# Turning queries two heads to a block and splitting them after the turn, keys' parts turned once

**Trace summary.** How to read it: one execution, slowest core, us unless ns; L and a number is a source line. 1 busy time by engine, 2 the same in 40 slices (tenths; PEclk the granted TensorE clock), 3 DMA queues, 4 the chain that set the end, 5 groups by cost and what they waited for, 6 DMA issues and landing times.

```text
span 1538.0 us, 22348 instructions
## 1 busy us (share of the span) xinstructions
PE 1503.4 (98%) x8943; PEld 1242.6 (81%) x8943; DVE 747.9 (49%) x1431; ACT 467.3 (30%) x1035; POOL 644.6 (42%) x573
## 2 busy tenths in 40 slices
PE   8999999999999999999999999999999999999997
PEld 6798788886788887888878977889768888878886
DVE  5596710656423335622497584126570137371257
ACT  1246710145410123411144485002571003242010
POOL 3461045720245453155773400556204554423662
PEclk9999999999999999999999999999999999999999
DMA  9420012317222222124431100223301222211421
GB/s 337 116 78 29 1 55 83 100 59 245 83 69 82 69 69 76 27 71 178 133 118 42 51 23 10 74 77 92 108 31 55 82 70 68 69 49 55 165 82 69
DMA packets 80486, 128.69 MB, mean 84 GB/s; under 512 B 16444, under 2 KB 29184, under 8 KB 80384
## 3 DMA queue, kind: packets, MB, share of 16 engines
q1 hardware_dynamic: 78144, 122.03, 25.7%
q10 hardware_dynamic: 2240, 5.24, 0.9%
HBM read 120.96 MB, written 6.30 MB: 83 GB/s over the span
## 4 chain that ended last, share of the span: by engine, by line
PE 85%; DVE 8%; ACT 2%; issue 2%; POOL 2%; DMA 0%; POOLq 0%; DVEq 0%; ACTq 0%
PE pb L1058 58%; PE pb L1203 6%; PE pb L1329 4%; PE pb L1278 3%; PE pb L1083 3%; PE pb L1246 2%; PE pb L1002 2%; PE pb L1253 1%; PE pb L1508 1%; DVE ks L2172 1%; PE pb L1373 1%; DVE xh L2677 1%; DVE pr L2334 1%; PE pb L1231 0%; DVE xh L2694 0%
## 5 line engine op out<-in xcount | busy, mean ns | idle before, releaser
L1058 PE MATMUL pb<-wsp,act_T 128*128 128x512 f32 x3048 | 713.2, 391 | 4.8 <-POOL wsp L884 2.2
L1058 PEld LDWEIGHTS pb<-wsp,act_T 128*128 128x128 f32 x3048 | 568.0, 188 | 129.3 <-issue 7.1
L881 POOL CAST wsp<-raw 128x1024 fp32r<-128x1024 f32 x128 | 136.3, 1065 | 667.5 <-PE pb L1058 578.5
L884 POOL TENSOR_TENSOR wsp<-raw,wsp 128x512 fp32r<-128x512 f32 x268 | 361.5, 1370 | 10.3
L1058 PE MATMUL pb<-wsp,yT 128*128 128x512 f32 x720 | 165.7, 389 | 0.0
L1058 PEld LDWEIGHTS pb<-wsp,yT 128*128 128x128 f32 x720 | 135.0, 188 | 27.9
L2646 DVE SCALAR_TENSOR_TENSOR mt<-tg,pb 128x512 f32<-128x512 f32 x40 | 27.4, 685 | 216.6 <-PE pb L1058 215.8
L1937 ACT ACTIVATE tg<-pb 128x512 f32<-128x512 f32 x60 | 36.0, 600 | 275.8 <-PE pb L1058 275.8
L1278 PE MATMUL pb<-ident,pr 128*128 128x128 f32 x480 | 73.5, 274 | 3.3 <-ACT pT L1820 2.3
L2646 DVE SCALAR_TENSOR_TENSOR merged<-tg,pb 128x512 f32<-128x512 f32 x20 | 13.8, 688 | 119.9 <-PE pb L1058 119.9
L2334 DVE TENSOR_SCALAR pr<-pr,rden 128x640 f32<-128x640 f32 (+2 forms) x128 | 69.0, 539 | 4.6
(11 more groups left out here) (305 smaller groups left out, 1958.7 us busy)
## 6 DMA issues: line engine op xcount, KB each, us to landing
raw<-in_w_in SPq DMA_DIRECT2D x112, 512.0 KB, 3.6
raw<-in_w_mod SPq DMA_DIRECT2D x32, 512.0 KB, 4.6
raw<-in_w_branch SPq DMA_DIRECT2D x24, 512.0 KB, 3.6
raw<-in_w_out SPq DMA_DIRECT2D x16, 512.0 KB, 3.6
stage<-in_w_mod SPq DMA_DIRECT2D x28, 256.0 KB, 7.4
raw<-in_w_in SPq DMA_DIRECT2D x16, 256.0 KB, 5.0
xh<-in_x_sample SPq DMA_DIRECT2D x6, 512.0 KB, 5.8
out<-xh ACTq DMA_DIRECT2D x5, 512.0 KB, 3.1
```

The source lines that it names most:

```text
L881: pool.tensor_copy(hi, raw[:, p % 3, :, 0:width]).then_inc(raw_hi, 1)
L884: ins = pool.tensor_tensor(lo[:, j, :], raw[:, p % 3, j, 0:width], hi[:, j, :].bitcast(F32), ALU.subtract)
L1058: mm = pe.matmul(dst, lhs(a, k, t), w[:, wa, j, 0:width], start=(k == 0 and n == 0), stop=(i == count - 1 and j == 1 and n == 2))
```

**Timings so far.**

- time of the runs, median of 3: 1540.68 us
- time of the profiled execution, and its span: 1540.21 us, 1538.0 us
- TensorE busy: 1503.4 us (98%)
- VectorE / ScalarE / GpSimd busy: 747.9 / 467.3 / 644.6 us
- granted TensorE clock: 0.998
- chain that ended last: TensorE 85%, VectorE 8%, ScalarE 2%, issue 2%, GpSimd 2%
- TensorE's turns in the chain, L1083: 3%

**Computes.**

```python
qa = apply_rope(rms_norm(q_heads(qa, ATT_KV, ATT_GROUP), qk_gain[0]), cos, sin)
ka = apply_rope(rms_norm(kv_heads(ka, ATT_KV), qk_gain[1]), cos, sin)
k_all = jnp.concatenate([ka, ck_a.astype(ka.dtype)], axis=2)
ya = merge_heads(attend_blocks(qa, k_all, v_all, None))
...
qw = apply_rope(q_heads(qw, WIN_KV, WIN_GROUP), cos, sin)
kw = apply_rope(kv_heads(kw, WIN_KV), cos, sin)
yw = merge_heads(attend_band(qw, kw, vw, ck_w.astype(kw.dtype), cv_w.astype(vw.dtype), sink))
```

**Patch.** The queries' rounding (L1650) and subtraction in token layout go. TensorE turns `tokq` unsplit, two heads to a block, so a tile has 4 blocks and one PSUM bank where it had 8 and two. ScalarE then copies each half of the partitions, rounding, to its place in `qT` (two instructions of 64 partitions), and VectorE subtracts from PSUM into the other half (two of 64 partitions); this subtraction, not the copy, now hands on the tile and frees the bank. Keys are rounded and subtracted once and turned as 2 blocks a tile where it had 4; ScalarE copies each part to both halves of `kT` (four instructions of 64 partitions). VectorE's subtractions of queries (`q_lo`) are moved: those of tiles 2 and 3 stand behind the last two gates of `z`, ahead of the first maximum, and the context tile's stands in the third step of the attention loop.

```diff
-        tokq = at("tokq", [P, T, NH, 2, HD], F32, y_at)
+        tokq = at("tokq", [P, T, 2, NH, HD], F32, y_at)
...
-                        psum.take((br, what, t), *((b,) if what == "kT" else (b, b + 1)))
+                        psum.take((br, what, t), b)
...
                             pe.wait_ge(k_ready[l], bi * (T + 1) + t + 1)
-                            transpose_blocks((br, "kT", t), lambda i: ks[:, t, i // 2, i % 2, :, :]
-                                             .rearrange("p a d -> p (a d)"), 2 * KV)
+                            transpose_blocks((br, "kT", t), lambda v: ks[:, t, v, :, :].rearrange("p a d -> p (a d)"), KV)
                         else:
-                            pe.wait_ge(q_ready[l], bi * T + t + 1)
-                            transpose_blocks((br, "qT", t),
-                                             lambda i: tokq[:, t, i, :, :].rearrange("p a d -> p (a d)"), NH)
+                            if br == "C" and t == LT:
+                                wait_done(pe, (br, "q", t))
+                            else:
+                                pe.wait_ge(pre_done[l], bi * T + t + 1)
+                            transpose_blocks((br, "qT", t), lambda j: tokq[:, t, 0, 2 * j:2 * j + 2, :]
+                                             .rearrange("p a d -> p (a d)"), NH // 2)
...
                         wait_full(act, (br, what, t))
                         if what == "kT":
-                            act.copy(kT[:, :, :, tile_cols(SLOT[t])].rearrange("p v a q -> p (v a) q"),
-                                     bank((br, "kT", t)).rearrange("p (v q) -> p v q", v=4))\
-                                .then_inc(*done((br, "kT", t)))
+                            src = bank((br, "kT", t))[:, 0:KV * P].rearrange("p (v q) -> p v q", v=KV)
+                            for a in range(2):
+                                for e in range(2):
+                                    ins = act.copy(kT[e * HD:(e + 1) * HD, :, a, tile_cols(SLOT[t])],
+                                                   src[a * HD:(a + 1) * HD])
+                            ins.then_inc(*done((br, "kT", t)))
                         else:
-                            act.copy(qT[:, :, tile_cols(t)], pair((br, "qT", t), P)).then_inc(*done((br, "qT", t)))
+                            src = bank((br, "qT", t)).rearrange("p (j q) -> p j q", q=P)
+                            for e in range(2):
+                                half = slice(e * HD, (e + 1) * HD)
+                                ins = act.copy(qT[half, e::2, tile_cols(t)], src[half])
+                            ins.then_inc(q_hi[l], 1)
...
                 def q_lo(br, t):
                     bi, _ = branch(br)
                     dve.wait_ge(q_hi[here[0]], bi * T + t + 1)
-                    dve.tensor_tensor(tokq[:, t, :, 1, :], tokq[:, t, :, 1, :], tokq[:, t, :, 0, :],
-                                      ALU.subtract).then_inc(q_ready[here[0]], 1)
+                    src = bank((br, "qT", t)).rearrange("p (j q) -> p j q", q=P)
+                    for e in range(2):
+                        half, other = (slice(a * HD, (a + 1) * HD) for a in (e, 1 - e))
+                        ins = dve.tensor_tensor(qT[other, e::2, tile_cols(t)], src[half],
+                                                qT[half, e::2, tile_cols(t)].bitcast(F32), ALU.subtract)
+                    ins.then_inc(*done((br, "qT", t)))
...
                         q_path(br, 0)
                         q_path(br, 1)
-                        q_lo(br, 0)
                         q_path(br, 2)
-                        q_lo(br, 1)
                         gate_z(0)
                         q_path(br, 3)
-                        q_lo(br, 2)
                         gate_z(1)
                         q_path(br, 4)
-                        q_lo(br, 3)
-                        q_lo(br, 4)
+                        q_lo(br, 0)
+                        q_lo(br, 1)
                     gate_z(2)
+                    q_lo(br, 2)
                     gate_z(3)
+                    q_lo(br, 3)
...
                             normalise(s - 1)
+                        if s == 2:
+                            q_lo(br, LT)
                         if s == NL:
                             maximum_context()
```

More of the change, by code:

```diff
@@ L312, in plan_layer @@
                 if s == 1:
-                    psum.take((br, "qT", LT), *((6, 7) if br == "A" else (4, 5)))
+                    psum.take((br, "qT", LT), 7 if br == "A" else 5)
                 if s == NL:
@@ L505, in trunk_kernel @@
         pT = at("pT", [P, 2, T, 4, P], F32, arena + 23040)
-        ks = at("ks", [P, T + 1, KV, 2, 2, HD], F32, arena + 79360)
+        ks = at("ks", [P, T + 1, KV, 2, HD], F32, arena + 79360)
         edges = at("edges", [P, 6, P], BF16, arena + 87552)
@@ L578, in trunk_kernel @@
         q_hi = each("q_hi")
-        q_ready = each("q_ready")
         k_hi = each("k_hi")
@@ L1639, in of_q @@
                     wait_full(act, (br, "q", t))
-                    act.mul(tokq[:, t, :, 1, :], bank((br, "q", t)).rearrange("p (h d) -> p h d", h=NH),
+                    act.mul(tokq[:, t, 0, :, :], bank((br, "q", t)).rearrange("p (h d) -> p h d", h=NH),
                             1.0 if br == "A" else SCALE).then_inc(*done((br, "q", t)))
[L1644 to L1650, removed]
                 if l == 0:
@@ L1684, in k_rounded @@
                             src = kv_of[:, t, 0, :] if t < T else cached[:, bi, 0, :]
-                            act.copy(ks[:, t, :, 0, :, :].bitcast(F32R),
-                                     src.rearrange("p (v d) -> p v d", v=KV).unsqueeze(2)
-                                     .to_broadcast([P, KV, 2, HD])).then_inc(k_hi[l], 1)
+                            act.copy(ks[:, t, :, 0, :].bitcast(F32R), src.rearrange("p (v d) -> p v d", v=KV))\
+                                .then_inc(k_hi[l], 1)
                     def turned(what, t):
@@ L1719, in attention @@
                             turned("kT", t)
-                        q_rounded(br, 4)
                         turned("kT", 5)
@@ L1734, in attention @@
                         hi_part(3)
-                        q_rounded(br, 0)
                         turned("kT", 0)
-                        q_rounded(br, 1)
                         turned("kT", 1)
@@ L1741, in attention @@
                         turned("kT", 3)
-                        q_rounded(br, 2)
                         turned("kT", 4)
@@ L1746, in attention @@
                         turned("qT", 0)
-                        q_rounded(br, 3)
                         turned("qT", 1)
-                        q_rounded(br, 4)
                         gate_tanh(2)
@@ L1994, in _ @@
                     of_q("A", 2)
-                    q_rounded("A", 0)
-                    q_rounded("A", 1)
                     of_kv(3)
@@ L2000, in _ @@
                     hi_piece(z)
-                    q_rounded("A", 2)
                     of_q("A", 3)
@@ L2007, in _ @@
                     hi_piece(z + 3)
-                    q_rounded("A", 3)
         @block.vector
@@ L2170, in k_lo @@
                         src = (kv_of[:, t, 0, :] if t < T else cached[:, bi, 0, :]).rearrange("p (v d) -> p v d", v=KV)
[L2171 to L2174, removed]
+                        dve.tensor_tensor(ks[:, t, :, 1, :], src, ks[:, t, :, 0, :], ALU.subtract)\
+                            .then_inc(k_ready[here[0]], 1)
                 def q_squares(t):
@@ L2179, in q_squares @@
                         dve.wait_ge(pre_done[here[0]], t)
-                    q = tokq[:, t, :, 1, :]
+                    q = tokq[:, t, 0, :, :]
                     step(dve.tensor_tensor(rtmp[:, 0:512].rearrange("p (h d) -> p h d", h=NH), q, q, ALU.mult))
@@ L2782, in _ @@
                     remainder(3)
-                    q_lo("A", 0)
                     q_path("A", 1)
@@ L2787, in _ @@
                     remainder(4)
-                    q_lo("A", 1)
                     q_path("A", 2)
-                    q_lo("A", 2)
                     q_squares(3)
```

**Estimate beforehand.** TensorE was taken to bound the kernel, with the queries' turns on its chain. -13.9 (turns) + 8 (starts) + 1 (layer 1's bank) - 1 (no rounding wait) = about -6 us, 1534.7 us; range 1527 to 1542 us.

**After the run.** Run time stayed within half a per cent, up by 0.32%.

The changed kernel takes 1545.22 us (median of 7 runs, 1543.95 to 1547.19) against 1540.68 us, a ratio of 1.0032 with a 95% interval of 1.0022 to 1.0042. It is 4.5 us slower; 6 us less were forecast. The page of the changed kernel: span, busy time, chain by engine.

What follows compares the result with a forecast made beforehand.

Steps and rivals of the forecast that it cites:

- what bounds the kernel and what a block is worth: Gate projection: TensorE bounds the kernel, busy 98% of the span; a block turned is worth 0.109 us of the chain.
- all 128 blocks off the path, 13.9 us: Four sections: dropping 80 blocks of queries and 48 of keys takes 128 x 0.109 = 13.9 us off TensorE's path.
- the 1 us that queries give back as their turns no longer wait for a rounding: Turns of queries: they no longer wait for a rounding beforehand, which gives back some 1 us.
- with part of that hidden I count 2 us a section: Start of each attention loop: subtractions of tile 3 and the context tile cost 2 us a section, 8 us in four.
- 1.8 us for tile 3 and 1.4 for the context tile: Attention loop's start: first maximum some 1.8 us later; context tile's subtraction puts up to 1.4 us into the third step.
- the 1 us counted for layer 1: Layer 1: tiles 2 and 3 turn into one bank and must wait for a subtraction, costing 1 us.
- the strongest way to the other side: Every loop start loses all 3.2 us of both subtractions, VectorE catches up later: some 18 us, 1545 us; chance of slower 0.10.
- The rival of the clock: Loop starts: TensorE's clock, falling after the gaps, is the price; raised with the experiments, no chance given.

**Why the prediction was wrong.**

**The main cause.** The time went into VectorE's queue at the start of each attention loop. There the subtraction of query tile 3 stands ahead of the first maximum and that of the context tile in the third step, while TensorE waits for the loop to fill. With 124 of 128 columns of these two subtractions left out and the order of all work kept, the kernel took 1535.6 us in place of 1545.2, and the four starts (the 16 us after the last step of the gate projection) lost 3.3 us against the kernel before in place of 12.5. So these subtractions, with what follows from them, account for 9.6 us, more than the whole slowdown of 4.5. Putting them elsewhere with all work kept (tile 3 turned earlier in three sections, the context tile's subtraction in the sixth step) gave 1539.0 us, level with the kernel before.

**Right: what bounds the kernel and what a block is worth.** TensorE's turns were priced at 0.109 us a block, not at the 272 ns that one lasts. A tile of queries fell from 0.87 to 0.44 us in the chain, and the gate projection with its turns became 2.59 us shorter in both C sections, which is 24 blocks (12 of keys, 12 of query tiles 0 to 2) at 0.108 us.

**Wrong: all 128 blocks off the path, 13.9 us.** The turns gave 8.6 us. 32 of the blocks, those of tile 3 and of the context tile, are turned after the last step of the projection: 32 x 0.109 = 3.5 us that TensorE saves while it is about to wait for the tanh, the gate, the maximum and the exponential anyway. In branch A of layer 1 the saving was used up (+0.1 us): the gate of z came later on VectorE, behind two subtractions and the keys', and TensorE waited 2.5 us for it where it had waited 0.9; behind that wait its granted clock fell to a mean of 0.64 for 4.8 us. In three of the kernels measured afterwards the clock stayed at 1.00 behind the same wait, and this section gave 1.45 us.

**Right in size, not in reason: the 1 us that queries give back as their turns no longer wait for a rounding.** In the trace of the kernel before no turn waits for one, or for the subtraction behind it. The first section did give 3.5 us where 24 blocks are 2.6: TensorE had waited 0.7 us there for a gate of z, which stood behind two subtractions of queries in VectorE's queue. In the changed kernel they stand behind that gate, and the wait is gone.

**Wrong: "with part of that hidden I count 2 us a section".** The sizes were right: 1.8 us for tile 3 and 1.4 for the context tile were forecast, and the chain of the first section shows 1.68 (3.24 against 1.56 us from the projection's end to the first maximum) and 1.37. But nothing is hidden: the starts lost 3.2, 2.9, 3.6 and 2.8 us, 12.5 in all. Against them stand the 8 us and the 1 us counted for layer 1, where tile 3's turn waits for tile 2's subtraction to free the bank; that wait was 1.0 us in branch A of layer 1, and is part of the 3.6. The last gate, the maximum and the exponential follow each other, and TensorE waited for them: 2.7 us in the first section, ahead of its second group of scores. This is the strongest way to the other side that the prediction named, with 18 us and 1545 us; its condition, that all 3.2 us are lost at every start, came true, though VectorE had nothing to catch up later: the loops after the start are as long as before, but for a wait for weights in one. That its 1545 us is the measured time is partly luck: it takes the whole 13.9 us off and puts 18 on, and the runs show 8.6 and 12.5. The Trainium skill, in "PSUM — Partial Sum Buffer", section "Engine vs sequencer instructions", says that VectorE's queue is strictly first in, first out; the trace agrees: in the first section the first scores started at 121.17 us, and VectorE took their maximum only from 124.23, behind the subtraction.

**The sum.** -8.6 for the turns and +12.5 for the starts is +3.9 us, against 4.5 measured.

**The rival of the clock.** After the gaps TensorE's granted clock fell to a mean of 0.82 in the first start. With products that nobody reads in the gaps it stayed at 1.00 in both starts of branch A, and these still lost 2.8 and 3.6 us: there the chain runs for the most part over VectorE and ScalarE, and the lower clock is at most 0.4 us of the 3.2 that the first start lost. In branch C the added products lengthened the starts themselves, but the chain of the changed kernel answers: for 12.3 us behind the projection it holds no work of TensorE, and the clock is back at 1.00 when TensorE enters it again.

**Why the moves gave only part back.** Each of the two moves alone gave 0.4 and 1.2 us, neither clear of the noise, together 6.2. Two things are in the chain. The context tile's subtraction still costs its 1.37 us in the sixth step, as VectorE is still the engine that the loop waits for there; with both moves the first C section keeps 1.36 us. (Branch A of layer 1, whose tile 3 stayed in place, keeps 3.2.) And in branch C a TensorE at the lower clock came into the chain: with tile 3 alone moved the clock's mean was 0.66 over 10 us of the first C start. With both moves it was 1.00 there, but 0.50 for 3 us of the second, where 16 matmuls took 1.01 us in place of 0.57; the second lost 0.9 us more than the first, with the same work in the same order.

**What stays open.** How much of each single move the clock took back in branch C is not separated by a run, nor why the clock falls in one section and not in its twin.

**What to carry to other kernels.**

Price work that moves to another engine by where it lands in that engine's queue: a start at which the others have nothing to do but wait for one engine's result took the instructions put ahead of it in full here, though that engine was busy for 48% of the span. A later place helps only where the chain has left that engine. A saving on the bound engine counts only up to the point at which it begins to wait; what it saves after that is idle time. When a start is lengthened by two pieces, take both away together before judging either: one alone gave nothing clear of the noise, both 6 us.

**What the runs showed that was not expected.**

The same gap does not always bring TensorE's clock down. In branch A of layer 1 TensorE waits 2.5 us for the gate of z in the changed kernel and in the one with the subtractions left out. The windows of the 4.8 us behind that wait, in this order:

```profile
866.20:871.00 4.80, 4.80 (x23) 4.76 (x24) 1.92 (x3) 1.47 (x4) 0.00 (x0) 0.64 0.01 3
```

```profile
861.20:866.00 4.80, 4.79 (x33) 4.78 (x34) 1.98 (x3) 1.98 (x6) 0.00 (x0) 1.00 0.02 3
```

In the first the mean clock is 0.64, between the two levels, and 23 matmuls start where 33 do in the second; this section's turns differ by 1.5 us against the kernel before (+0.1 us in the changed kernel and in those with one move, -1.45 in the other three). Here TensorE is the bound, so the clock does cost time: 1.5 us, where it was at most 0.4 in a start of branch A.
